# Channel-norm mean: four finished chunks added on GpSimd, then one TensorE product by the share matrix in place of four

## The edit

GpSimd, which is waiting for the variance at that point, adds chunks 0 and 1 when they are done (tap 91), chunks 4 and 5 when both have been copied to `y`, and then the two sums. TensorE multiplies `share` once by the total, instead of by each of the four chunks; chunks 6, 7, 2 and 3 stay separate products. A new tile of 2 KB for each partition holds the sums, at an address that `sig0` used before.

```diff
+        early_sum = at("early_sum", [P, 2, SEQ], f32, stage_at + 8192)
...
+        early_sums = sem("early_sums")
...
             nc.gpsimd.memset(plan[:, 0:2, 0:1], 0).then_inc(moe_set, 1)
+            pool.wait_ge(u_done, 8)
+            pool.wait_ge(tap_seq, 91)
+            nc.gpsimd.tensor_tensor(early_sum[:, 0, :], y[:, 0, :], y[:, 1, :], ALU.add).then_inc(early_sums, 1)
+            pool.wait_ge(y_pe, 2)
+            nc.gpsimd.tensor_tensor(early_sum[:, 1, :], y[:, 4, :], y[:, 5, :], ALU.add).then_inc(early_sums, 1)
+            pool.wait_ge(early_sums, 2)
+            nc.gpsimd.tensor_tensor(early_sum[:, 0, :], early_sum[:, 0, :], early_sum[:, 1, :], ALU.add).then_inc(early_sums, 1)
             pool.wait_ge(var_sb, 1)
...
             pe.wait_ge(u_done, 8)
             pe.wait_ge(tap_seq, 91)
-            mean_sum(0, True, False)
-            mean_sum(1, False, False)
-            for n in range(DC - VECTOR_CHUNKS):
+            pe.wait_ge(early_sums, 3)
+            nc.tensor.matmul(bank[0][:, 0:SEQ], share, early_sum[:, 0, :], start=True, stop=False)
+            for n in range(2, DC - VECTOR_CHUNKS):
                 pe.wait_ge(y_pe, n + 1)
                 mean_sum(VECTOR_CHUNKS + n, False, False)
             pe.wait_ge(tap_seq, TAPS * VECTOR_CHUNKS)
```

## The program it belongs to

```python
def conv_module(h, w_pw1, b_pw1, w_dw, b_dw, ln_g, ln_b, w_pw2, b_pw2):
    a = h @ w_pw1 + b_pw1
    u = a[..., :D_MODEL] * jax.nn.sigmoid(a[..., D_MODEL:])
    u = lax.conv_general_dilated(
        u, w_dw[:, None, :], window_strides=(1,), padding=[(CONV_WIDTH - 1, 0)],
        dimension_numbers=('NWC', 'WIO', 'NWC'), feature_group_count=D_MODEL) + b_dw
    uf = u.astype(jnp.float32)
    mu = jnp.mean(uf, axis=-1, keepdims=True)
    var = jnp.mean(jnp.square(uf - mu), axis=-1, keepdims=True)
    un = ((uf - mu) * lax.rsqrt(var + EPS) * ln_g.astype(jnp.float32) + ln_b.astype(jnp.float32)).astype(h.dtype)
    return jax.nn.silu(un) @ w_pw2 + b_pw2
```

## The kernel as it stood

| | us |
|---|---|
| median of 3 runs | 1543.62 |
| lowest to highest | 1542.24 to 1543.65 |
| the profiled execution, its own time | 1543.26 |
| its span in the trace | 1541.4 |
| TensorE busy (share of the span) | 1488.7 (97%) |
| VectorE busy | 1249.6 (81%) |
| ScalarE busy | 1027.3 (67%) |
| GpSimd busy | 202.6 (13%) |

### One profiled run, no edit

How to read it: one execution, slowest core, us unless ns; L and a number is a source line. 1 busy time by engine, 2 the same in 40 slices (tenths; PEclk the granted TensorE clock), 3 DMA queues, 4 the chain that set the end, 5 groups by cost and what they waited for, 6 DMA issues and landing times.

```text
span 1541.4 us, 21899 instructions
## 1 busy us (share of the span) xinstructions
PE 1488.7 (97%) x7149; PEld 1226.7 (80%) x7150; DVE 1249.6 (81%) x1103; ACT 1027.3 (67%) x996; POOL 202.6 (13%) x142
## 2 busy tenths in 40 slices
PE   8999999999999998999999999999999999999997
PEld 7888778888879976777887888788778878887875
DVE  6843768454468968998888989999999999999998
ACT  5344444343446847986776777888788878887885
POOL 0000000000000003896103201000140023000000
PEclk9999999999999989999999999999999999999999
DMA  9754455646545147999999999999999999999994
GB/s 340 247 198 136 136 191 164 216 166 198 191 131 192 53 167 264 393 394 343 396 396 325 385 381 334 366 385 394 358 393 384 395 350 395 387 388 356 393 378 179
DMA packets 197794, 456.19 MB, mean 296 GB/s; under 512 B 9083, under 2 KB 17867, under 8 KB 197709
## 3 DMA queue, kind: packets, MB, share of 16 engines
q1 hardware_dynamic: 193340, 444.84, 79.8%
q0 software_dynamic: 1728, 5.27, 0.9%
q10 hardware_dynamic: 2640, 4.93, 0.9%
HBM read 452.90 MB, written 2.11 MB: 295 GB/s over the span
## 4 chain that ended last, share of the span: by engine, by line
PE 84%; DVE 9%; issue 4%; ACT 2%; DVEq 0%; DMA 0%; POOL 0%; POOLq 0%; ACTq 0%
PE bank L2239 18%; PE bank L2231 11%; PE bank L2232 11%; PE bank L2229 7%; PE bank L2334 6%; DVE wlo L1344 6%; PE bank L2322 4%; PE bank L2279 3%; PE bank L2270 3%; PE bank L2271 3%; PE bank L2324 2%; PE bank L2325 2%; PE bank L2617 2%; PE bank L2650 1%; PE bank L2835 1%
## 5 line engine op out<-in xcount | busy, mean ns | idle before, releaser
L1344 DVE TENSOR_TENSOR wlo<-raw,whi 128x2048 fp32r<-128x2048 f32 x410 | 926.5, 2290 | 168.0 <-ACT whi L723 165.8
L723 ACT ACTIVATE whi<-raw 128x2048 fp32r<-128x2048 f32 x410 | 774.7, 1919 | 304.1 <-PE bank L2232 172.9
L2239 PE MATMUL bank<-wlo,xx 128*128 128x512 f32 x1200 | 325.9, 394 | 14.1 <-DVE wlo L1344 12.9
L2239 PEld LDWEIGHTS bank<-wlo,xx 128*128 128x128 f32 x1200 | 222.4, 188 | 74.5 <-DVE wlo L1344 29.4
L2231 PE MATMUL bank<-whi,xx 128*128 128x512 f32 x640 | 251.5, 393 | 2.5 <-DVE xx L1378 1.3
L2232 PE MATMUL bank<-whi,xx 128*128 128x512 f32 x640 | 249.3, 390 | 0.0
L2229 PE MATMUL bank<-whi,xx 128*128 128x512 f32 x560 | 155.9, 400 | 3.6 <-DVE xx L1806 2.9
L2231 PEld LDWEIGHTS bank<-whi,xx 128*128 128x128 f32 x640 | 120.3, 188 | 28.6 <-issue 2.0
L2232 PEld LDWEIGHTS bank<-whi,xx 128*128 128x128 f32 x640 | 120.3, 188 | 24.5
L2229 PEld LDWEIGHTS bank<-whi,xx 128*128 128x128 f32 x560 | 102.9, 188 | 30.0 <-issue 9.8
L603 POOL TENSOR_SCALAR onehot<-mats,slot 128x64 fp32r<-128x64 f32 x48 | 106.3, 2232 | 0.2
(11 more groups left out here) (368 smaller groups left out, 1907.2 us busy)
## 6 DMA issues: line engine op xcount, KB each, us to landing
raw<-in_moe_w_gu SPq DMA_DIRECT2D x216, 1024.0 KB, 8.0
raw<-in_moe_w_down SPq DMA_DIRECT2D x108, 1024.0 KB, 8.6
raw<-in_ffn_w_gu SPq DMA_DIRECT2D x28, 1024.0 KB, 5.1
raw<-in_ret_w_in SPq DMA_DIRECT2D x24, 1024.0 KB, 6.5
raw<-in_ffn_w_down SPq DMA_DIRECT2D x14, 1024.0 KB, 5.0
raw<-in_ret_w_out SPq DMA_DIRECT2D x8, 1024.0 KB, 5.0
raw<-in_conv_w_pw SPq DMA_DIRECT2D x16, 512.0 KB, 4.0
spare<-in_moe_w_gu SPq DMA_DIRECT2D x8, 1024.0 KB, 8.5
```

The lines of the kernel that those rows point to most:

```text
L723: nc.scalar.activation(whi[base % SPLIT][:, :], ring[place][:, :], ACT.Copy).then_inc(hi_done, 1)
L1344: nc.vector.tensor_tensor(wlo[base % SPLIT][:, :], ring[home(base, six)][:, :], whi[base % SPLIT][:, :].bitcast(f32), ALU.subtract).then_i ...
L2239: last = nc.tensor.matmul(dst[:, :], both, wl, start=False, stop=kc == DC - 1)
```

## Timing with the edit

New time over old: 1.0048, so close to no change.

| | before | changed | ratio, 95% interval |
|---|---|---|---|
| first measurement, median of 6 runs each, us | 1542.42 | 1549.39 (1544.68 to 1550.49) | 1.0048 (1.0034 to 1.0063) |
| again on another chip, 19 and 4 runs, us | 1541.86 | 1550.57 (1548.57 to 1551.27) | 1.0051 (1.0033 to 1.0069) |

The change made the kernel 7.0 to 8.7 us slower; 1543.2 us had been predicted, with 1545.4 us as the upper end. The profiled execution of the first measurement took 1544.68 us, with a span of 1542.8 us; a profiled execution of the second took 1550.72 us, with a span of 1548.8 us.

What follows compares the result with a forecast made beforehand. TensorE was taken to set the pace; of 1.36 us saved by three fewer products, about 0.4 us was on the path and carried to the end, within run scatter. Forecast 1543.2 us, range 1541.0 to 1545.4.

Steps and rivals of the forecast that it cites:

- GpSimd is in time: Before the mean products: GpSimd's last two adds end near 530.5 us, or 532.3; the sum may come at 533.4 without cost.
- The estimate of 1.3 us for an add of 256 columns: GpSimd's early adds: four times the 0.32 us of a 64-column operation, so an estimated 1.3 us for each add.
- a range of costs: GpSimd operations in the profile before were taken to cost between 0.32 us for 64 columns and 2.18 us.
- The way to slower: Mean products: TensorE's 0.9 us gap brings its clock's fall forward 2 to 3 us, giving 1545.5 us; over 0.2% slower: 0.06.
- a wait for chunk 7: TensorE, through with the new product and chunk 6 by about 533.4 us, waits some 0.9 us for ScalarE's copies of chunk 7.
- The gain: Mean products: three fewer look like 1.36 us, mostly off the path; mean ready near 535.7 instead of 536.13 us, 0.4 earlier.
- a delay here is carried to the end: Behind the mean, the chain is serial through norm and second pointwise product, so the 0.4 us should carry to the end.

## Looking back

### Why the prediction was wrong

**The main cause.** GpSimd's first add got no turn while VectorE's depthwise taps ran one behind the other: it took 15.84 us instead of 0.72, the sum was ready 4.1 us after TensorE's last tap product, and TensorE, which takes the sum as its first mean product, stood idle for 4.24 us. Its granted clock fell from 1.00 to 0.50 in that time, and in the slower execution that was profiled it stayed there for 23.9 us, where the kernel before had 13.6 us. Runs show both steps. VectorE is what holds the add: with VectorE paused for it, the first add took 2.02 us and ended 0.58 us after VectorE's last tap, and put behind all of VectorE's work it took 0.72 us. TensorE's wait is what costs: with the adds kept and held just as long, but TensorE not waiting for them, the kernel took 1541.83 us (before: 1541.86), and with the wait kept, but filled with 16 products of zeros, 1542.46 us (the changed kernel on the same chip: 1550.57).

**The step that failed: GpSimd is in time.** The prediction had the three adds finished by 530.5 us, or 532.3 with each of the last two at 2.2 us, and allowed the sum until 533.4. They were finished at 537.1. The estimate of 1.3 us for an add of 256 columns was even too long; undisturbed it is 0.71 to 0.73 us. What was missed is that GpSimd's time depended on VectorE, which was busy in every window from 500 to 532 us, while both engines read on-chip memory. In the changed kernel the first add ended only 0.59 us after VectorE's last instruction. The trace of before had the sign, in the expert stage:

```profile
633.00 0.32 POOL L646 TENSOR_TENSOR w<-planf,route 128x64 f32<-128x64 f32 x1
633.02 2.44 DVE L1344 TENSOR_TENSOR wlo<-spare,whi 128x2048 fp32r<-128x2048 f32 x1
...
633.40 2.18 POOL L647 TENSOR_TENSOR w<-w 128x32 f32<-128x32 f32 x1
```

VectorE's instruction here is a split: it forms the low part of a block of weights from two tensors. The GpSimd operation of 64 columns began 0.02 us before the split and took 0.32 us; that of 32 columns began 0.38 us into it, took 2.18 us and ended 0.12 us behind it. The prediction read that pair as a range of costs, and not as one cost with and without a wait for VectorE.

The Trainium skill, "SBUF — State Buffer", section "Who interferes with whom", says that a VectorE instruction with two SBUF inputs contends with a GpSimd instruction that reads SBUF, and that the one that comes second blocks. The taps, and the split and the scaling of the router weights behind them, each read two tensors from SBUF, and the trace agrees, with 15.84 us against 0.72. Here the add was passed by a whole row of VectorE's instructions, and not only by the one that it met.

**The way to slower was named, and mis-sized.** The prediction saw that a new gap on TensorE could bring the fall of the clock forward by 2 to 3 us, at a price of some 2 us from a gap of 0.9 us; the 1545.5 us that this gave stood just above its range. The gap was 4.24 us, and the fall came at 535.0 or 536.1 us instead of 539.1. The gap that it had in mind, a wait for chunk 7, did no such harm where it came without the wait for the sum: in the kernel with VectorE paused it was 0.74 us, the clock fell 6.4 us after the last tap product as before, and it was low for 13.7 us against 13.6. Between the kernel before and the 1550.72 us execution the ledger up to the transposes of the residual, which TensorE makes some 39 to 46 us behind its last tap product, is: 4.24 us of waiting; 1.15 us more for the mean products (4.62 us for five at half clock, 3.47 us for eight at full); 1.78 us more from the subtraction of the mean to the variance (7.95 against 6.17); 0.35 us from a later last tap product; and 0.2 us less in the rest. That makes 7.3 us, and the spans differ by 7.4.

**The gain was right, and too small to matter.** Fewer mean products were to save about 0.4 us, since chunk 7 comes late whatever is done about the others. With the sum made in time by pausing VectorE, the mean products ended 3.16 us after the last tap product instead of 3.47, 0.3 us earlier, with the forecast wait for chunk 7 (0.74 us). So even without the collision the change was worth about 0.3 us.

**That a delay here is carried to the end was right.** 7.3 us at the transposes were 7.4 us of the span where the gather of rows that follows had the same clock in both executions. Four profiles have the clock low for about 10.2 us behind the mean, and so compare by themselves. From the last tap product to the transposes it is 37.77 us with the adds held but not waited for, 40.92 with the gap filled, 43.17 in the changed kernel (1544.68 us) and 43.48 with the adds put behind VectorE's work. The mean is later than in the first by 3.14, 5.39 and 5.70 us, and the transposes by 3.15, 5.40 and 5.71: of a late mean nothing is made up.

**What stays open.** With the adds put behind all of VectorE's work, TensorE waited just as long (4.55 us), and the kernel took 1545.85 us, 3.4 us more than before and not 7 to 9. The only execution of the changed kernel on that chip took 1544.72 us. Profiles of the changed kernel show the clock low for 17.1 us in two pieces (1544.68 us) or for 23.9 us in one (1550.72 us), and nine of its eleven executions, of 1548.6 to 1551.3 us, had a mean granted clock of 0.986 or 0.987; with the later start of the adds it was 0.988 to 0.993. Why the clock fares worse in the one than in the other was not settled. The kernel with the filled gap came out only 0.6 us above before (0.9 us less to 2.5 us more, by the interval), though its mean is 3.1 us later. The lateness is still there at a like clock: its two executions with a mean clock of 0.994 took 1539.49 and 1538.99 us, the two of before 1536.44 and 1536.48. Over all its executions the clock was higher than before (median 0.992 against 0.990), so the clock seems to have given back what the wait still cost; why it stayed up was not settled.

### What to carry to other kernels

Before work is given to an idle GpSimd, look at what VectorE does in that stretch: while VectorE runs a dense row of instructions with two on-chip inputs, a GpSimd operation that reads on-chip memory may end only when the row ends, as here (15.84 us against 0.72), so work that is ready should not stand behind its result. A consumer that runs in order can take such a result last; that was not tried, and here the sum, ready at 537.1 us, would have been late even as the last product, which the kernel before had done by 536.1. When TensorE must wait in a chain that goes on with TensorE work, price the wait with the clock behind it: products of no use in the gap brought the time back to that of before, within the scatter, although the mean stayed 3.1 us late.

### What the runs showed of the hardware

- A GpSimd add of 128x256 float32 takes 0.71 to 0.73 us when VectorE is idle. Held up, it ended 0.58 to 0.60 us after VectorE stopped, in the kernel with the pauses and in the changed one, so at most some 0.15 us of its work was done in the 15 us before (an estimate from these times). VectorE's taps kept their pace (48 in 19.08 us, 47 in 18.70 before).
- The hold is not the same for every operation: in the expert stage most short GpSimd operations, of 7 to 32 columns, took 2.1 to 2.3 us, about the length of one VectorE split (2.29 us), although splits there also follow one another; they were passed by one instruction and not by a row of them. What makes the difference was not tried.
- With an idle time of 4.24 us on TensorE the lower clock lasted 17 to 24 us, against 13.6 us before. TensorE was busy again from 537.3 us on, at half clock and with short gaps, and it had the full clock for the second pointwise product only from 555.5 or 560.0 us on, against 552.7 before.
